# Modulation quarters, both ends of an output projection, and a row tile loaded by column blocks

### What is the reference?

```python
mod = silu(c) @ w_ada + b_ada                    # 24 blocks of 512 columns: "A" 0..23
shift1, scale1, gate1, shift2, scale2, gate2 = split(mod, 6)
h = layernorm(x) * (1 + scale1) + shift1
o_a = rmsnorm(chunk_attention(q_a, k_a, v_a))    # parts of h @ w_in
o_b = rmsnorm(hgrn2(q_b, f_b, i_b)) * silu(g_b)  # a scan over the sequence
mix = concat(o_a, o_b) @ w_o                     # the output projection
x = layernorm(ALPHA * x + gate1 * mix, ln1_g, ln1_b)
h = layernorm(x) * (1 + scale2) + shift2
x = layernorm(ALPHA * x + gate2 * ((silu(h @ w_gate) * (h @ w_up)) @ w_f2), ln2_g, ln2_b)
```

### What was edited?

The A block of a history group runs all its four quarters in that group, one after each of the I units 4 to 7; before, two quarters stood after the I units 6 and 7 and two after the first F (or K) units of what follows. At the start of the output projection the third tile's first 14 blocks go ahead of the transposes of step 6 (`fin`), the small normalisation of step 6 goes ahead on ScalarE and VectorE, and the scan of step 7 is cut into its two halves. The four first row tiles of x are loaded by column blocks of 512, the last two blocks after `wo(0, 3)`. At the end, `wo(0, 7)` is cut in two around `h2_tr(3)`, and VectorE and ScalarE take the row work in another order.

```diff
@@ -325,6 +325,7 @@
     mod_out = [sig("mod_out%d" % i) for i in range(3)]
     S1_in = sig("S1_in")
     SH1_in = sig("SH1_in")
+    x1c_in = [sig("x1c_in%d" % i) for i in range(4)]
     x1_in = [sig("x1_in%d" % i) for i in range(8)]
     ln1g_in = sig("ln1g_in")
     ln1b_in = sig("ln1b_in")
@@ -612,8 +613,11 @@
             x1_in[T].inc(s.dma_start(out=x1[T], in_=xs[1024 + T * 128:1024 + (T + 1) * 128, :]), "x", by=16)
 
         s.wait_ge(pe_unit.h, pe_unit.at("G", 3, 15))
-        for T in range(4):
-            x1_load(T)
+        for nb in range(4):
+            if nb == 2:
+                s.wait_ge(pe_unit.h, pe_unit.at("wo", 0, 3))
+            for T in range(4):
+                x1c_in[nb].inc(s.dma_start(out=x1[T][:, nb * 512:(nb + 1) * 512], in_=xs[1024 + T * 128:1024 + (T + 1) * 128, nb * 512:(nb + 1) * 512]), "x", by=16)
         s.wait_ge(pe_o.h, pe_o.at("r", 7, 3))
         s.wait_ge(v_gate.h, v_gate.at("qt", 7, 1))
         for T in range(4, 8):
@@ -815,13 +819,9 @@
             x_tr(T)
         for gr in range(4):
             unit("F", gr, 0, 0)
-            if gr > 1:
-                unit("A", 6 + gr, lo=8, hi=12)
             if gr == 0:
                 x_tr(4)
             unit("F", gr, 0, 1)
-            if gr > 1:
-                unit("A", 6 + gr, lo=12, hi=16)
             if gr == 0:
                 x_tr(5)
             else:
@@ -843,21 +843,23 @@
             if gr > 0:
                 k_ds(gr - 1, 1)
             unit("I", gr, 4)
+            if gr > 0:
+                unit("A", 7 + gr, lo=0, hi=4)
             unit("I", gr, 5)
+            if gr > 0:
+                unit("A", 7 + gr, lo=4, hi=8)
             if gr > 0:
                 ln_tr(6 + 2 * gr)
             unit("I", gr, 6)
             if gr > 0:
-                unit("A", 7 + gr, lo=0, hi=4)
+                unit("A", 7 + gr, lo=8, hi=12)
             unit("I", gr, 7)
             if gr > 0:
-                unit("A", 7 + gr, lo=4, hi=8)
+                unit("A", 7 + gr, lo=12, hi=16)
                 ln_tr(7 + 2 * gr)
 
         unit("K", 0, 1, 0)
-        unit("A", 10, lo=8, hi=12)
         unit("K", 0, 1, 1)
-        unit("A", 10, lo=12, hi=16)
         k_tr(3, 0)
         unit("K", 0, 2, 0)
         unit("K", 0, 2, 1)
@@ -1116,7 +1118,7 @@
                 else:
                     pe.wait_ge(v_z1.h, v_z1.at("m", *WO[n - 6]))
             once(a_oT, "a", 3, 15)
-            once(a_oT, "r", 5, 3)
+            once(a_oT, "r", 4 if n < 16 else 5, 3)
             if n < 16 and hi == 16:
                 once(a_oT, "r", 6, T)
             for kc in range(lo, hi):
@@ -1127,14 +1129,13 @@
         wo(0, 0, 0, 14)
         ds_o(6, 3)
         wo(0, 1, 0, 14)
+        wo(0, 2, 0, 14)
         fin(6, 0)
-        wo(0, 2, 0, 7)
         fin(6, 1)
-        wo(0, 2, 7, 14)
+        wo(0, 0, 14, 16)
+        fin(6, 2)
+        wo(0, 1, 14, 16)
         tr_at(7, 0)
-        fin(6, 2)
-        wo(0, 0, 14, 16)
-        wo(0, 1, 14, 16)
         fin(6, 3)
         wo(0, 2, 14, 16)
         tr_at(7, 1)
@@ -1186,8 +1187,9 @@
         wo(0, 5)
         wo(0, 6)
         h2_tr(2)
-        wo(0, 7)
+        wo(0, 7, 0, 8)
         h2_tr(3)
+        wo(0, 7, 8, 16)
 
         pe.wait_ge(a_h2.h, a_h2.at(3, 1))
         after = {2: 4, 3: 5, 4: 6, 5: 7}
@@ -1522,15 +1524,21 @@
             rstd(rsR[n % 2][:], lnR[:], ssR[n % 2][:], 1.0 / 128, "r", n)
 
         def r_exp(n):
+            if n == 7:
+                r_ss(6, 3)
+                r_rstd(6)
             for hh in range(2):
-                if hh == 1 and n >= 1:
+                if hh == 1 and n == 7:
+                    r_out(6, 0)
+                    r_out(6, 1)
+                elif hh == 1 and n >= 1:
                     r_ss(n - 1, 3)
                 a.wait_ge(v_gate.h, v_gate.at("c", n, hh))
                 a_gate.inc(act(lnf[:, hh, :], cc[:, hh, :], AF.Exp, scale=-1.0), "en", n, hh)
                 if n > 0:
                     a.wait_ge(v_gate.h, v_gate.at("qt", n - 1, hh))
                 a_gate.inc(act(ep[:, hh, :], cc[:, hh, :], AF.Exp), "ep", n, hh)
-            if n >= 1:
+            if 1 <= n < 7:
                 r_rstd(n - 1)
             a.wait_ge(v_gate.h, v_gate.at("dd", n))
             if n >= 2:
@@ -1609,8 +1617,8 @@
         r_ln(7)
         r_exp(7)
         r_sbf(7, 0)
-        for p in range(4):
-            r_out(6, p)
+        r_out(6, 2)
+        r_out(6, 3)
         r_sbf(7, 1)
         r_ss(7, 0)
         r_sbf(7, 2)
@@ -1659,11 +1667,11 @@
         h2_copy(0)
         x1_rstd(3)
         h2_copy(1)
+        h2_copy(2)
+        h2_copy(3)
         z_rstd(4)
-        h2_copy(2)
         z_rstd(5)
         z_rstd(6)
-        h2_copy(3)
         z_rstd(7)
         x1_rstd(4)
         tables_silu()
@@ -1829,11 +1837,9 @@
             if gr < 3:
                 stats(T + 3)
             ln_b(T + 1)
-            if gr > 1:
-                proj("A", 6 + gr)
+            proj("A", 7 + gr)
             h_chain(gr)
         proj("K", 0, 1, 1)
-        proj("A", 10)
         stats(14)
         stats(15)
         h_tok(3, 0)
@@ -1923,8 +1929,8 @@
         v_state.inc(v.memset(ps[4][64:128, 0:256], 0.0), "at0")
 
 
-        def r_scan(n):
-            for hh in range(2):
+        def r_scan(n, halves=(0, 1)):
+            for hh in halves:
                 v.wait_ge(a_gate.h, a_gate.at("ln", n, hh))
                 if n > 0:
                     v.wait_ge(a_gate.h, a_gate.at("e0", n - 1))
@@ -1934,6 +1940,8 @@
                 bv = bb[:, hh, :].rearrange("p (j t) -> p j t", t=128)
                 v_gate.inc(v.tensor_tensor(out=cc[:, hh, :].rearrange("p (j t) -> p j t", t=128), in0=bv, in1=bv[:, :, 63:64].to_broadcast([128, 4, 128]),
                                            op=ALU.subtract), "c", n, hh)
+            if 1 not in halves:
+                return
             v.tensor_tensor(out=dd[:, :, 0:3], in0=bb[:, :, 191:512:128], in1=bb[:, :, 63:384:128], op=ALU.subtract)
             v_gate.inc(v.tensor_tensor(out=dd[:, :, 3:4], in0=bb[:, :, 511:512], in1=bb[:, :, 447:448], op=ALU.subtract), "dd", n)
 
@@ -2038,7 +2046,8 @@
             if n_ == 0:
                 v.wait_ge(g1_in.h, g1_in.at("row"))
             v_z1.inc(v.tensor_tensor(out=ztmp[n_ % 2][:], in0=ps[WO_BANK[nb, T]], in1=g1bc[:, cols], op=ALU.mult), "m", nb, T)
-            v.wait_ge(x1_in[T].h, x1_in[T].at("x"))
+            sem = x1c_in[nb] if T < 4 else x1_in[T]
+            v.wait_ge(sem.h, sem.at("x"))
             v.wait_ge(v_z1.h, v_z1.at("m", nb, T))
             v_z1.inc(v.scalar_tensor_tensor(out=x1[T][:, cols], in0=x1[T][:, cols], scalar=ALPHA, in1=ztmp[n_ % 2][:], op0=ALU.mult, op1=ALU.add,
                                             accum_out=smt[T][:, nb:nb + 1]), "z", nb, T)
@@ -2087,20 +2096,21 @@
             v.wait_ge(pe_unit.h, pe_unit.at("f1", j, th_, "u"))
             v_act.inc(v.tensor_tensor(out=actT[j][:, th_ * 512:(th_ + 1) * 512], in0=sgb[n_ % 2][:], in1=ps[2 * ((n_ + 1) % 2) + 1], op=ALU.mult), j, th_)
 
-        r_scan(7)
+        r_scan(7, (0,))
         r_post(6, 3)
-        r_nk(7)
-        r_init(7)
         r_fin(6, 0)
         r_fin(6, 1)
+        r_scan(7, (1,))
+        r_nk(7)
+        r_fin(6, 2)
+        z_tile(0, 0)
+        r_init(7)
+        r_fin(6, 3)
         r_mask(7, 0)
-        r_fin(6, 2)
-        r_fin(6, 3)
+        z_tile(0, 1)
         r_mask(7, 1)
+        z_tile(0, 2)
         r_post(7, 0)
-        z_tile(0, 0)
-        z_tile(0, 1)
-        z_tile(0, 2)
         r_mask(7, 2)
         r_post(7, 1)
         z_tile(0, 3)
@@ -2154,12 +2164,12 @@
         h2_c(2)
         z_tile(3, 7)
         h2_d(2)
+        h2_c(3)
         z_tile(0, 4)
+        h2_d(3)
         z_mean(4)
-        h2_c(3)
         z_tile(0, 5)
         z_mean(5)
-        h2_d(3)
         z_tile(0, 6)
         z_mean(6)
         x1_a(4)
@@ -2168,12 +2178,12 @@
         x1_b(4)
         x1_a(5)
         x1_b(5)
-        h2_c(4)
         f1_mul(0)
         x1_a(6)
+        h2_c(4)
+        x1_b(6)
+        f1_mul(1)
         h2_d(4)
-        f1_mul(1)
-        x1_b(6)
         h2_c(5)
         x1_a(7)
         f1_mul(2)
```

### Where does the old version spend its time?

The page is one execution under the profiler, slowest core; times in us unless marked ns, Lnnn a source line. Parts: engine busy times, 40 slices in busy tenths (PEclk is TensorE's granted clock), DMA queues, the critical chain, the costliest instruction groups (busy, mean ns, idle before and its releaser), DMA issues.

```text
span 2063.1 us, 33155 instructions; the slowest of 8 cores (2033.8 to 2063.1 us)
## 1 busy us (share of the span) xinstructions
PE 1820.4 (88%) x12355; PEld 975.7 (47%) x12355; DVE 846.6 (41%) x1425; ACT 607.9 (29%) x1263; POOL 351.4 (17%) x482
## 2 busy tenths in 40 slices
PE   0117987989999999998897999999999999999997
PEld 0115665647566555555343444444444444444443
DVE  4004663367878874665587500010010100033058
ACT  3005543256666665666145400000000000000000
POOL 1121221211211022101012122222122211111100
PEclk9999998999999999999898999999999999999999
DMA  9999688777886349534879299989887765996866
GB/s 230 155 146 200 113 100 141 112 100 107 114 123 107 55 59 140 61 51 91 202 189 166 61 136 120 104 91 114 82 97 76 76 77 79 174 162 103 133 175 213
DMA packets 270541, 249.42 MB, mean 121 GB/s; under 512 B 10448, under 2 KB 252592, under 8 KB 265008
## 3 DMA queue, kind: packets, MB, share of 16 engines
q0 software_dynamic: 249216, 167.80, 67.3%
q1 hardware_dynamic: 21168, 79.50, 12.2%
HBM read 391.91 MB, written 23.12 MB: 201 GB/s over the span
## 4 chain that ended last, share of the span: by engine, by line
PE 75%; DMA 12%; DVE 4%; issue 3%; ACT 3%; POOL 1%; another core or an unknown queue 1%; DVEq 0%; ACTq 0%; POOLq 0%; SPq 0%
PE pp_S L1208 14%; PE pp_ps L1208 14%; DMA sb_slot<-w_ada 10%; PE pp_ps L746 9%; PE pp_ps L742 8%; PE pp_H L1223 6%; PE pp_S L1223 6%; PE pp_ps L1223 4%; PE pp_S L746 2%; PE pp_H L935 2%; DMA sb_adaX<-w_ada 2%; PE pp_ps L1123 2%; PE pp_S L919 2%; PE pp_S L742 1%; PE pp_S L1123 1%
## 5 line engine op out<-in xcount | busy, mean ns | idle before, releaser
L1208 PE MATMUL pp_S<-sb_h2T,sb_slot 128*128 128x512 bf16 x1408 | 314.3, 382 | 6.6 <-ACT sb_h2T L1267 6.6
L1208 PE MATMUL pp_ps<-sb_h2T,sb_slot 128*128 128x512 bf16 x1408 | 311.0, 379 | 0.0
L1208 PEld LDWEIGHTS pp_S<-sb_h2T,sb_slot 128*128 128x128 bf16 x1408 | 137.8, 98 | 172.8 <-issue 11.3
L1208 PEld LDWEIGHTS pp_ps<-sb_h2T,sb_slot 128*128 128x128 bf16 x1408 | 136.9, 98 | 163.9
L432 POOL DMA_DIRECT2D sb_slot<-w_f x176 | 130.6, 782 | 443.6 <-PE pp_ps L1208 414.3
L759 PE MATMUL pp_H<-sb_c_act,sb_slot 128*128 128x1 bf16 x512 | 14.8, 165 | 151.2 <-DMA sb_slot<-w_ada 151.2
L742 PE MATMUL pp_ps<-sb_hT,sb_slot 128*128 128x512 bf16 x592 | 132.3, 379 | 9.4 <-ACT sb_th L1267 5.6
L742 PE MATMUL pp_ps<-sb_hT,sb_half 128*128 128x512 bf16 x592 | 140.1, 382 | 0.0
L2088 DVE TENSOR_TENSOR sb_actT<-sb_sgb,pp_S 128x512 bf16<-128x512 f32 x44 | 30.2, 687 | 267.6 <-PE pp_S L1208 267.6
L2088 DVE TENSOR_TENSOR sb_actT<-sb_sgb,pp_ps 128x512 bf16<-128x512 f32 x44 | 30.2, 687 | 261.6 <-PE pp_ps L1208 261.6
L1223 PE MATMUL pp_S<-sb_ringE,sb_actT 128*128 128x512 bf16 x528 | 129.5, 379 | 0.0
(11 more groups left out here) (210 smaller groups left out, 2545.6 us busy)
## 6 DMA issues: line engine op xcount, KB each, us to landing
sb_slot<-w_f POOLq DMA_DIRECT2D x176, 256.0 KB, 15.3
sb_slot<-w_ada POOLq DMA_DIRECT2D x80, 512.0 KB, 17.9
sb_ringE<-w_f POOLq DMA_DIRECT2D x44, 512.0 KB, 10.6
sb_xb<-xs SPq DMA_DIRECT2D x16, 1024.0 KB, 18.1
sb_slot<-w_in POOLq DMA_DIRECT2D x64, 256.0 KB, 10.8
sb_half<-w_in POOLq DMA_DIRECT2D x64, 256.0 KB, 13.2
sb_slot<-w_o POOLq DMA_DIRECT2D x20, 512.0 KB, 9.7
sb_x1p<-xs SPq DMA_DIRECT2D x8, 1024.0 KB, 11.6
```

What stands on the lines that cost most here:

```text
L1208: mm = pe.matmul(ps[b_ + part], slot16[i][:, kc, part * 256 + c0:part * 256 + c0 + 128], h2T[:, kc, th_ * 512:(th_ + 1) * 512], start=kc = ...
```

### What were the times without the change?

| what | value |
|---|---|
| time, median of 3 | 2057.06 us |
| the profiled execution: time, and span of its slowest core | 2064.68 us, 2063.1 us |
| spans of the 8 cores | 2033.8 to 2063.1 us |
| granted TensorE clock of the cores, share of full speed | 0.983 to 0.989 |
| TensorE matmul busy | 1820.4 us, 88% |
| VectorE, ScalarE busy | 846.6 us (41%), 607.9 us (29%) |
| 1,040 matmuls of 128x256 (line 746, half-width slots) | 123.2 us busy |
| 592 matmuls of 128x512 (line 742, in the low banks) | 132.3 us busy |
| first and last start of a `wo` matmul | 971.0 and 1103.3 us |

### What happened to the run time?

Change in run time: +0.91%.

The change made the kernel slower: 2080.01 us (median of 4 runs) against 2059.84 us, a ratio of 1.0091 with a 95% interval of 1.0054 to 1.0128, or about 19 us.

A forecast was written before the change was run, and what follows sets the result against it. TensorE was taken to set the end wherever it has work, its waits being what can be won. History 3 us slower, start 6 and end 3 us faster, about 0.5 us for a steadier clock: 2050.5 us, range 2041 to 2058.

The forecast's parts named there:

- History: Modulation blocks in the history: each lands within 2 us of before, TensorE stops for it sooner; 3 us slower in sum.
- paid about once: In the history, one group's loss starts the next group's loads later, so the loss counts about once: 3 us slower.
- Start of the projection: Start of the output projection: third tile fills a 4.7 us wait, fourth tile starts some 6 us earlier; 6 us less.
- A new wait of 3 us: Start of the output projection: ScalarE's second exponentials stand behind the copies of step 6, a new wait of 3 us.
- End: End of the output projection: half tile and early copies hide most of a 4.9 us wait; 3 us of 13.6 won.
- a steadier clock: Whole kernel: a steadier clock gains about 0.5 us.
- The rival named in the prediction: History's loss paid in both groups (8 us), new wait on ScalarE eats most of the start's gain: 2061 us.

### Why was the prediction wrong?

The main cause of the measured loss is the load of x by column blocks: in the kernel before it alone cost 0.68% (0.44 to 0.92), about 14 us, and with whole tiles put back in the changed kernel the ratio to the kernel before fell from 1.0091 to 1.0021. The second is the history's new order: alone 0.47% (0.32 to 0.61), about 9.6 us. The orders at the two ends, alone, changed the time by -0.08% (-0.26 to +0.09). The three sum to 1.07%; the whole change measured 0.91% (0.54 to 1.28).

**The step that failed: only waits already there were priced.** The prediction took TensorE's present waits as all that was at stake and put the new shape of x's transfers at nothing, without a reason. Those transfers share the engines with the weights of the output projection, and the kernel before had no room to spare: on core 2 the last block of those weights had 0.02 MB left to move when a burst of 7 MB came on the other queue (0 to 0.04 MB on the 8 cores). In narrow pieces x moved 0.25 MB per microsecond of the engines against 0.33 MB whole; 0.8 to 1.3 MB of weights were still to come at the burst, and TensorE stood still for 6 to 25 us, 15.9 us in the mean of the 8 cores. Asking for all column blocks at once did not help (ratio 1.0118, wait 13.4 us in the mean), so it is the cut of x and not its deferral; holding the burst back until the weights had landed took the wait away on every core (ratio 1.0048, with the history's new order still in it). What was left at the burst is not the whole of it: with whole tiles in the changed kernel 0.15 to 0.96 MB were left too, and the wait was at most 3.9 us on the four cores whose profile can be used. With column blocks the last weights also took longer, on core 5 some 24 us against 13 us for about as much (0.38 and 0.34 MB); why stays open. Narrow rows and small transfers were changed together and were not told apart.

**Why it weighs so much: the time is that of the slowest core.** The wait for the weights differs from core to core (0 to 19.3 us with the column blocks alone). In the runs behind that ratio the mean of the eight cores' spans grew by 6.7 us, the slowest core's by 12.6 us.

**History: right in kind, too small, and its "paid about once" failed.** The prediction said that the blocks would land within 2 us of where they did, that TensorE would stop for them sooner with more work left, and that this would cost 3 us, since the delay in one group moves the next group's loads back with it. They landed no sooner: a block asked for 4.4 us sooner after the weights ahead of it (some 10 us were forecast) landed 36 us after them, where it had landed some 32 us after them before. TensorE did stop for them sooner. But the loss is paid in each group, because the next loads go out later, while the next block is again needed sooner: two stops of about 10 us on one core, where on the same chip the old order had one of 4.1 us. The history took 204.6 us in the mean of the cores against 189.8 us on that chip, and on the other chip, in runs with the rest of the change too, 206.3 and 208.6 us against 198.2 us with the old order. The cost of the old waits was not a constant of the kernel: on six of the eight cores of the 189.8 us profile the old order stopped once, for 1 to 4 us, and there the new order had little to win and 10 us to lose.

**Start of the projection: the size was right, one reason was not.** The fourth tile was forecast 6 us earlier; the stretch from the first tile to the last transpose of step 7 fell from 36.6 to 31.1 us, and the first tile came 1.8 us sooner. A new wait of 3 us was forecast where ScalarE's second exponentials stand behind the copies of step 6, and the profile shows one of 2.9 us. But what TensorE waits for there is VectorE, which had the keys and queries of step 7 ahead of those rows (989.92 to 992.74 us on core 2) and paused for ScalarE by only about 0.1 us. The 3 us were luck.

**End: the mechanism was right, the size too large.** The 4.9 us wait before the SwiGLU went, but a new one of 3.4 us for the rows of tile 4 came in its first tiles, whose `h2_c` now stands behind other work on VectorE. With the new ends alone the way to the SwiGLU took 3.5 us less in the mean than with the old ends on the same chip (99.8 against 103.3 us), and the SwiGLU's first matrix 4.7 us more (629.4 against 624.7 us). Of the 3 us forecast nothing is left.

**The two ends together** were forecast at 9 us and measured 1.6 us, with an interval from 5.3 us gained to 1.8 us lost. The stretches in the two profiles of that chip add up to 6 us gained (5.5 at the start, 1.8 ahead of it, 3.5 on the way to the SwiGLU, less 4.7). Over the runs behind the ratio the mean of the eight cores' spans fell by 3.8 us (standard error 1.5 us), the slowest core's by 1.7 us. So on the mean core the ends gain some 4 us, and the slowest core, which had a longer history in this profile (199.4 us on core 0 against 189.8 us in the mean), shows less of it; the rest was not settled.

**The small terms.** The 0.5 us for a steadier clock does not show: the granted clock of the cores was 0.983 to 0.989 before and 0.981 to 0.989 after. The rival named in the prediction, 2061 us by a history paid in both groups (8 us) and a start whose gain is mostly eaten, was right in its first half (9.6 us) and wrong in its second, and it left out the larger cause.

### What carries over to other kernels?

Before a load is cut into smaller pieces or moved, look at what else is on the transfer engines then, and at how much of it is left when the next burst comes: a load that just finishes in time has no slack to give, and it can cost far more than its remainder once it shares with a burst in larger packets (6 to 25 us here, for 0.8 to 1.3 MB). Asking for a block sooner need not bring it sooner when the transfers ahead of it fill the engines (here it came some 4 us later); needing it sooner then only moves the stop forward. Look at every core: a load that is just met on one is just missed on another, and the slowest sets the time. A list of present waits bounds what a change can win, not what it can lose.

### What did the runs show of the hardware that was not expected?

Weights left at the start of a burst do not fade out at their own rate. With 1.28 MB left at 1018.9 us on core 2 the 13th tile began at 1056.6 us, 37.7 us later, though 2.07 MB had taken 16 us alone in the kernel before. The queue with small packets had 37.6% of the engines at first; in the 16 us from 1034.9 us the two queues of the same core moved:

```profile
q1 hardware_dynamic: 685, 4.96, 84.4%
q0 software_dynamic: 380, 0.37, 15.7%
```

Here the counts are no longer packet for packet, and the tail of the weights is the slowest part. And x cost a third more of the engines' time for each MB in 256 KB transfers of 2 KB rows than in 1 MB transfers of 8 KB rows (0.25 against 0.33 MB per microsecond, core 5 of the two runs that differ in the cut of x alone).
